# Retention: the products of scores and values as three split passes

## The chip, the cores and the metric

The kernel runs on one core of one Trainium2 chip. The metric is the device time of one execution in microseconds. The core's engines work side by side and meet at semaphores: PE multiplies matrices, with its weight loads (PEld) in a row of their own in the trace; DVE (VectorE) and ACT (ScalarE) do the elementwise work; POOL (GpSimd) sums squares; SP starts the loads from memory.

## The reference

The model has two layers, a retention layer and a window-attention layer, each between two feed-forward blocks, on 256 tokens of 1024 features. The change concerns the retention alone. For each of four heads (keys and queries of 256 features, values of 512), it computes

```python
q = retnet_rotate(q); k = retnet_rotate(k) * (RET_DK ** -0.5)
...
scores = jnp.einsum('bchd,bmhd->bhcm', qc, kc) * decay_mask
inner = jnp.einsum('bhcm,bmhe->bche', scores, vc)
...
out = out * lax.rsqrt(jnp.mean(out * out, axis=-1, keepdims=True) + NORM_EPS)
out = out.reshape(b, s, dv).astype(h.dtype) * jax.nn.silu(g)
return out @ w_out
```

The kernel takes both chunks of 128 tokens at once, with a decay table over all 256 query positions, so that one product of scores and one of values stand for the inner and the cross term.

## The kernel before

All weights come in float32, one *unit* of 128x2048 after the other, into four slots. ACT rounds each unit to its high half (`w_hi`, type float32r, a copy that TensorE reads in one pass), DVE subtracts that from the unit for the low half (`w_lo`), and PE multiplies high by high, high by low and low by high, adding all three up in PSUM. Activations are split in the same way (`h`, `y_t`, `act_t`: high half first, low half behind it). This is what the diff calls a split product. Nearly all PE work of the kernel has this form.

Two products of the retention don't have it: the scores (from `q_rot` and `k_rot`) and the values' product (from `v_nat` and `s_mask`) are plain float32.

A head takes six units, u to u+5: queries, keys, the first half of the gate, two units of values, the second half of the gate. PE's order in one head (`ret_head` at L1434) is fixed by the program: queries (in passes: all high products, then all low ones), keys, first gate half, first value unit, scores (L1454 to L1460), second value unit, second gate half (in passes), values' product (L1465 to L1472), and on to the next head. The two heads of a loop round are `ret_head(0, i)` and `ret_head(1, i)`. Queries, keys and gate halves share PSUM banks 0 to 3 with the values; bank 4 holds scores, banks 5 and 6 the values' product.

DVE's order in one head (`ret_head` at L915): add the two halves of the queries (`add_halves(0)`), rotate them (`rotate`, L927), split a weight unit, add and rotate the keys, normalize the head before (`norm_y`, L983: the root over nine short steps, then two products over 128x1024), split, store, `add_halves(2)`, `scale_gate(2)`, split two units, **mask the scores** with the decay (L962 to L965), split(u+8), `add_halves(3)`, scale, split(u+9). Head 0 has the scaled rotation tables in place of the head before. ACT's order (`ret_head` at L458): `lo_half(0)`, split, `lo_half(1)`, split, `lo_half(2)`, split, store of the head before, split, copy of the values to `v_nat` (L490), gate, split, `lo_half(3)`, split, gate, squares of the values' product for the norm.

Four waits of PE matter here: for `add_halves(2)` ahead of the second gate half; for the rotated keys (`rot_ready`) ahead of the scores; for `v_copied`, `masked` and `y_done` ahead of the values' product; and for `add_halves(3)` (`pair_free`, L1438) ahead of the next head, whose queries go to the banks that `add_halves(3)` reads. After the last head the same wait stands ahead of the output projection (L1505).

Of the kernel before, what the change touches and what calls it, by code (L numbers as in the profile page):

```python
# [123 lines left out]
def trunk(nc, x_t, gains, w_in, w_out, w_ret, w_ret_out, w_kv, w_q, w_o, rot, decay, rope, head_gains,  # L124
# [16 lines left out]
    v_nat = at("v_nat", [P, 2, DV], F32, big + 36864)  # L141
# [14 lines left out]
    s_mask = at("s_mask", [P, 384], F32, aux + 8192)  # L156
    r_head = at("r_head", [P, T], F32, aux + 9728)
# [12 lines left out]
    y_sq = at("y_sq", [P, 4, T], F32, misc + 4096)  # L170
    rope_raw = at("rope_raw", [P, 2, 2, HD], F32, misc)
    gain_raw = at("gain_raw", [P, 2, 2, HD], F32, misc + 1024)
    tmp = at("tmp", [P, 2, 1024], F32, misc + 8192)
    q_t = [at(f"q_t{c}", [P, 4, T], F32, (big + 12288, misc + 8192)[c]) for c in range(2)]
# [47 lines left out]
    rot_ready, v_copied = sem("rot_ready"), sem("v_copied")  # L222
# [47 lines left out]
    with nc.Block() as block:  # L270
# [57 lines left out]
        def _(act):  # L328
# [129 lines left out]
            def ret_head(c):  # L458
# [19 lines left out]

                lo_half(0)
                split(u + 4)  # L480
                lo_half(1)
                split(u + 5)
                lo_half(2)
# [164 lines left out]
        def _(dve):  # L648
# [266 lines left out]
            def ret_head(c):  # L915
# [21 lines left out]

                def scale_gate(j):
                    nc.vector.tensor_tensor(t2[j % 2], t2[j % 2], same(r_row[:], 2), ALU.mult).then_inc(g_scaled, 1)

                add_halves(0)
                if c:
                    rotate(0, q_rot, q_cs)
                    split(u + 4)
                    add_halves(1)
                    rotate(1, k_rot, ret_cs)
                    norm_y(c - 1)
                    split(u + 5)
                    store_y(c - 1)
                else:  # L950
                    scaled_tables()
                    add_halves(1)
                    rotate(0, q_rot, q_cs)
                    rotate(1, k_rot, ret_cs)
                    split(u + 4)
                    split(u + 5)
# [7 lines left out]
                nc.vector.tensor_tensor(s_mask[:, T:T + P], ps[:, 4, T:T + P], decay_s[:, c, 0:P],  # L964
                                        ALU.mult).then_inc(masked, 1)  # L965
# [17 lines left out]
            def norm_y(c):  # L983
# [7 lines left out]
                rsqrt(n_v[:], n_t[:], r_head[:])  # L991
                chain.step(nc.vector.tensor_tensor(y_f[:].rearrange("p (b a) n -> p b a n", b=2),
# [24 lines left out]
            def retention():  # L1017
                for c in range(HEADS_R):
                    ret_head(c)
                last_head_sum()  # L1020
                norm_y(HEADS_R - 1)
                store_y(HEADS_R - 1)
                u = FIRST["ret_out", 0]
                for d in range(DT - 2):
                    out_evac(RET, d, (u + 4 + d,), 1.0, bank=d)
                out_evac(RET, 6, (), 1.0, bank=6)
                out_evac(RET, 7, (u + 10, u + 11), 1.0, bank=7)
# [189 lines left out]
        def _(pe):  # L1217
# [216 lines left out]
            def ret_head(hh, i):  # L1434
# [11 lines left out]
                for part in range(2):  # L1446
# [7 lines left out]
                    if part == 0:  # L1454
                        pe.wait_ge(rot_ready, 2 * c + 2)
                        for kb in range(2):
                            for e in range(2):
                                last = matmul(ps[:, 4, T * kb:T + P * kb], k_rot[:, e, kb * P:(kb + 1) * P],
                                              q_rot[:, e, kb * P:T], e == 0, e == 1)
# [6 lines left out]
                pe.wait_ge(masked, c + 1)  # L1466
                pe.wait_ge(y_done, c + 1)
                for e in range(4):
                    o = ps[:, 5 + e // 2, T * (e % 2):T * (e % 2 + 1)]
                    matmul(o, v_nat[:, 0, e * P:(e + 1) * P], s_mask[:, 0:T], True, False)  # L1470
                    last = matmul(o[:, P:T], v_nat[:, 1, e * P:(e + 1) * P], s_mask[:, T:T + P], False, True)
# [317 lines left out]
```

## Time and profile before

| | before |
|---|---|
| median of 3 runs | 1015.37 us (1015.3 to 1015.57) |
| profiled execution, its own time | 1015.4 us |
| its span, first to last instruction | 1013.6 us |
| PE busy | 1009.5 us (100% of the span) |
| PEld busy | 886.5 us (87%) |
| DVE busy | 786.3 us (78%) |
| ACT busy | 497.2 us (49%) |
| POOL busy | 101.4 us (10%) |
| DMA queue 1, share of 16 engines | 50.9% |
| granted TensorE clock, mean | 1.0 |

A row of the timeline gives the start in us from the span's start, the duration in us, engine, line, operation, what it writes and reads, its shape and a count; a note in square brackets is idle time of that engine just before it and what ended it. Rows of one kind in sequence are merged into one, whose duration reaches from the first start to the last end, and whose shape is that of the first. All matmuls are issued by a helper at L1219, so they are told apart by their tiles. Matmul records overlap, so a matmul's price is read from start to start, not from its duration. A float32 product leaves two matmul records, a float32r one leaves one.

### The profile page before, as it was taken

The numbers are of one execution on the slowest core, as the hardware profiler recorded it, in microseconds if no ns is written. First come the engines' busy times: TensorE is split into PE (matmuls) and PEld (weight loads), VectorE is DVE, ScalarE is ACT, GpSimd is POOL, SyncE is SP. The second block draws the span as 40 slices with busy tenths as digits, with TensorE's granted clock in tenths as the row PEclk, the third lists the DMA queues.
The fourth block names the chain that finished last, engine by engine and source line by source line (L and its number), as shares of the span: only waits on it lengthen the run. The fifth ranks groups of instructions, "written<-read, shape, count | busy, mean of one in ns | idle before, by whom it ended". The sixth has DMA issues, their size and how long they took to land.

```text
span 1013.6 us, 15818 instructions
## 1 busy us (share of the span) xinstructions
PE 1009.5 (100%) x5916; PEld 886.5 (87%) x5916; DVE 786.3 (78%) x886; ACT 497.2 (49%) x537; POOL 101.4 (10%) x103
## 2 busy tenths in 40 slices
PE   9999999999999999999999999999999999999998
PEld 8888888888888888888888888888897898888888
DVE  7988866797797878777767787787778977977743
ACT  7455435544443354454444454464447944544432
POOL 0000013201101052000013100001220041000000
PEclk9999999999999999999999999999999999999999
DMA  9664456652542454555455645535562344644461
GB/s 348 242 237 177 143 174 218 246 197 104 218 195 97 193 171 173 212 190 180 150 179 199 246 166 201 191 135 172 187 244 115 110 160 188 208 168 166 156 193 64
DMA packets 32295, 185.31 MB, mean 183 GB/s; under 512 B 3840, under 2 KB 6400, under 8 KB 16128
## 3 DMA queue, kind: packets, MB, share of 16 engines
q1 hardware_dynamic: 31968, 184.64, 50.9%
q8 instruction: 23, 0.38, 0.2%
q10 hardware_dynamic: 288, 0.16, 0.1%
q14 instruction: 16, 0.13, 0.0%
HBM read 183.73 MB, written 1.05 MB: 182 GB/s over the span
## 4 chain that ended last, share of the span: by engine, by line
PE 100%; DVE 0%; issue 0%; DVEq 0%
PE ps L1219 99%; PE ps L1585 1%; PE ps L1552 0%; PE ps L1544 0%; DVE x L841 0%; DVE ones L1125 0%; DVEq L1126 0%
## 5 line engine op out<-in xcount | busy, mean ns | idle before, releaser
L1219 PE MATMUL ps<-h,w_hi 128*128 128x512 f32 x1664 | 556.1, 393 | 0.0
L1219 PE MATMUL ps<-h,w_lo 128*128 128x256 f32 x1664 | 430.8, 279 | 0.0
L658 DVE TENSOR_TENSOR w_lo<-stage,w_hi 128x2048 fp32r<-128x2048 f32 (+1 forms) x190 | 398.2, 2105 | 29.3 <-ACT w_hi L339 29.1
L1219 PEld LDWEIGHTS ps<-h,w_hi 128*128 128x128 f32 x1664 | 310.1, 188 | 66.9 <-DVE w_lo L658 0.2
L339 ACT ACTIVATE w_hi<-stage 128x2048 fp32r<-128x2048 f32 (+1 forms) x190 | 326.7, 1727 | 5.6 <-PE ps L1219 4.7
L1219 PEld LDWEIGHTS ps<-h,w_lo 128*128 128x128 f32 x1664 | 302.1, 189 | 3.5
L1219 PE MATMUL ps<-act_t,w_hi 128*128 128x512 f32 (+1 forms) x726 | 240.0, 386 | 0.0
L1219 PE MATMUL ps<-act_t,w_lo 128*128 128x256 f32 x704 | 190.1, 279 | 0.0
L1219 PEld LDWEIGHTS ps<-act_t,w_hi 128*128 128x128 f32 x726 | 134.4, 188 | 28.4
L371 ACT ACTIVATE tmp<-ps 128x1024 f32<-128x1024 f32 x44 | 45.1, 1026 | 189.2 <-PE ps L1219 189.2
L1219 PEld LDWEIGHTS ps<-act_t,w_lo 128*128 128x128 f32 x704 | 130.4, 189 | 0.3
L740 DVE TENSOR_TENSOR tmp<-ps,tmp 128x1024 f32<-128x1024 f32 x44 | 53.8, 1223 | 68.4 <-ACT tmp L371 68.4
L404 ACT ACTIVATE tmp<-ps 128x256 f32<-128x256 f32 x39 | 14.8, 380 | 118.9 <-PE ps L1219 118.9
L1219 PE MATMUL ps<-w_hi,h 128*128 128x512 f32 x192 | 60.3, 395 | 0.0
L786 DVE SCALAR_TENSOR_TENSOR tmp<-ps,tmp 128x256 f32<-128x256 f32 x39 | 16.4, 421 | 53.9 <-ACT tmp L404 53.9
L376 ACT ACTIVATE tmp<-tmp 128x512 f32<-128x512 f32 x44 | 27.9, 633 | 61.9 <-DVE tmp L746 61.9
L746 DVE TENSOR_TENSOR tmp<-tmp,r_row 128x1024 f32<-128x1024 f32 x44 | 53.9, 1225 | 1.5
L1166 POOL TENSOR_TENSOR sq_sum<-x 128x256 f32<-128x256 f32 x5 | 3.1, 614 | 479.2 <-DVE x L788 416.2
L1175 POOL TENSOR_TENSOR sq_sum<-sq_sum,sq 128x256 f32<-128x256 f32 x31 | 45.3, 1461 | 2.4
L1219 PE MATMUL ps<-y_t,w_hi 128*128 128x512 f32 x128 | 43.3, 392 | 0.0
L1219 PEld LDWEIGHTS ps<-w_hi,h 128*128 128x128 f32 x192 | 35.1, 188 | 7.8 <-issue 0.7
L715 DVE SCALAR_TENSOR_TENSOR h<-x,gain,h 128x256 fp32r<-128x256 f32 (+1 forms) x48 | 32.5, 677 | 10.2 <-ACT h L350 10.2
(172 smaller groups left out, 746.9 us busy)
## 6 DMA issues: line engine op xcount, KB each, us to landing
stage<-w_in_dram SPq DMA_DIRECT2D x85, 1024.0 KB, 4.8
stage<-w_out_dram SPq DMA_DIRECT2D x64, 704.0 KB, 4.0
stage<-w_ret_dram SPq DMA_DIRECT2D x24, 1024.0 KB, 4.9
stage<-w_ret_out_dram SPq DMA_DIRECT2D x8, 1024.0 KB, 4.8
stage<-w_q_dram SPq DMA_DIRECT2D x4, 1024.0 KB, 6.3
stage<-w_o_dram SPq DMA_DIRECT2D x4, 1024.0 KB, 4.9
stage<-w_in_dram SPq DMA_DIRECT2D x8, 256.0 KB, 4.2
stage<-w_in_dram SPq DMA_DIRECT2D x2, 512.0 KB, 6.1
```

The costliest lines, as they stand in the source:

```text
L339: nc.scalar.activation(w_hi[:, s, 0:n], stage[:, s, 0:n], ACT.Copy).then_inc(hi_ready, 1)
L371: nc.scalar.activation(t, ps[:, 4 * (g % 2):4 * (g % 2) + 4, T:2 * T], ACT.Copy).then_inc(in_lo_half, 1)
L376: nc.scalar.activation(tmp[:, g % 2, 0:512], tmp[:, g % 2, 0:512], ACT.Silu).then_inc(in_silu, 1)
L404: nc.scalar.activation(tmp[:, d % 2, 0:T], ps[:, bank, T:2 * T], ACT.Copy, scale=scale).then_inc(out_lo_half, 1)
L658: nc.vector.tensor_tensor(w_lo[:, s, 0:n], stage[:, s, 0:n], w_hi[:, s, 0:n].bitcast(F32), ALU.subtract).then_inc(lo_ready, 1)
L715: nc.vector.scalar_tensor_tensor(h[:, ds(d + per * i, 1), T:2 * T], x[:, ds(d + per * i, 1), :], gain[:, ds(m * DT + d + per * i, 1)], h[: ...
L740: nc.vector.tensor_tensor(t, ps[:, 4 * (g % 2):4 * (g % 2) + 4, 0:T], t, ALU.add).then_inc(in_free, 1)
L746: nc.vector.tensor_tensor(t, t, same(r_row[:], 4), ALU.mult).then_inc(in_scaled, 1)
L786: chain.step(nc.vector.scalar_tensor_tensor(t, ps[:, bank, 0:T], scale, t, ALU.mult, ALU.add))
L1175: nc.gpsimd.tensor_tensor(sq_sum[:], sq_sum[:], sq[:], ALU.add).then_inc(sum_added, 1)
L1219: return nc.tensor.matmul(out_, w, x_, start=start, stop=stop)
L1585: last = nc.tensor.transpose(ps[:, P_T_BANKS[e][r], q * P:(q + 1) * P], s[:, h0 + head, kb * P:(kb + 1) * P], ident[:])
```

## The change

The scores and the values' product become split products. DVE and ACT make the halves:

- ACT rounds the rotated queries and keys to `rot_hi` (`rotated_hi`), DVE subtracts to `rot_lo` (`rotated_lo`), which takes the place of `q_rot` and `k_rot`.
- DVE keeps the masked scores in `s_mask`, rounds them to `s_hi` and subtracts to `s_lo`; `masked` is signalled after `s_lo`.
- ACT's copy of the values (`v_nat`) is now rounded to float32r, and DVE subtracts it from PSUM to `v_lo` (new signal `v_split`), behind `masked` and ahead of split(u+8).
- `norm_y` is cut in two: `head_norm` (sum and root) and `norm_y` (the two products), with `rotated_lo(1)` between them. In head 0, split(u+4) moves ahead of the keys' rotation.
- PE runs three matmuls for each one, waits for `rot_lo_ready` ahead of the scores, and for `v_split` too ahead of the values' product. The scores move behind the second value unit in the heads with `hh == 0` (heads 0 and 2); in heads 1 and 3 they stay behind the first, since the condition is `part == 1 - hh`.

```diff
@@ ACT, ret_head
+                def rotated_hi(j):
+
+                    act.wait_ge(rot_ready, 2 * c + j + 1)
+                    act.wait_ge(sum_added, added_for(RET) + c)
+                    nc.scalar.activation(rot_hi[j][:], (q_rot, k_rot)[j][:], ACT.Copy).then_inc(rot_hi_ready, 1)
+
                 lo_half(0)
                 split(u + 4)
+                if c:
+                    rotated_hi(0)
                 lo_half(1)
                 split(u + 5)
-                lo_half(2)
+                if c:
+                    rotated_hi(1)
+                    lo_half(2)
+                else:
+                    rotated_hi(0)
+                    lo_half(2)
+                    rotated_hi(1)
                 split(u + 6)
@@ DVE, ret_head
+                def rotated_lo(j):
+
+                    dve.wait_ge(rot_hi_ready, 2 * c + j + 1)
+                    nc.vector.tensor_tensor(rot_lo[j][:], (q_rot, k_rot)[j][:], rot_hi[j][:].bitcast(F32),
+                                            ALU.subtract).then_inc(rot_lo_ready, 1)
...
                 if c:
                     rotate(0, q_rot, q_cs)
                     split(u + 4)
+                    rotated_lo(0)
                     add_halves(1)
                     rotate(1, k_rot, ret_cs)
+                    head_norm(c - 1)
+                    rotated_lo(1)
                     norm_y(c - 1)
...
                     rotate(0, q_rot, q_cs)
+                    split(u + 4)
                     rotate(1, k_rot, ret_cs)
-                    split(u + 4)
+                    rotated_lo(0)
+                    rotated_lo(1)
                     split(u + 5)
...
-                nc.vector.tensor_tensor(s_mask[:, T:T + P], ps[:, 4, T:T + P], decay_s[:, c, 0:P],
-                                        ALU.mult).then_inc(masked, 1)
+                chain.step(nc.vector.tensor_tensor(s_mask[:, T:T + P], ps[:, 4, T:T + P], decay_s[:, c, 0:P], ALU.mult))
+                chain.step(nc.vector.tensor_scalar(s_hi[:], s_mask[:], 1.0, None, ALU.mult))
+                nc.vector.tensor_tensor(s_lo[:], s_mask[:], s_hi[:].bitcast(F32), ALU.subtract).then_inc(masked, 1)
+
+                dve.wait_ge(v_copied, c + 1)
+                nc.vector.tensor_tensor(v_lo, ps[:, 2:4, :], v_nat[:].bitcast(F32), ALU.subtract).then_inc(v_split, 1)
                 split(u + 8)
@@ PE, ret_head
-                    if part == 0:
-                        pe.wait_ge(rot_ready, 2 * c + 2)
+                    if part == 1 - hh:
+                        pe.wait_ge(rot_lo_ready, 2 * c + 2)
                         for kb in range(2):
                             for e in range(2):
-                                last = matmul(ps[:, 4, T * kb:T + P * kb], k_rot[:, e, kb * P:(kb + 1) * P],
-                                              q_rot[:, e, kb * P:T], e == 0, e == 1)
+                                out_, keys_, queries = ps[:, 4, T * kb:T + P * kb], slice(kb * P, (kb + 1) * P), slice(kb * P, T)
+                                matmul(out_, rot_hi[1][:, e, keys_], rot_hi[0][:, e, queries], e == 0, False)
+                                matmul(out_, rot_hi[1][:, e, keys_], rot_lo[0][:, e, queries], False, False)
+                                last = matmul(out_, rot_lo[1][:, e, keys_], rot_hi[0][:, e, queries], False, e == 1)
                         last.then_inc(score_done, 1)
...
+                pe.wait_ge(v_split, c + 1)
                 pe.wait_ge(y_done, c + 1)
                 for e in range(4):
-                    o = ps[:, 5 + e // 2, T * (e % 2):T * (e % 2 + 1)]
-                    matmul(o, v_nat[:, 0, e * P:(e + 1) * P], s_mask[:, 0:T], True, False)
-                    last = matmul(o[:, P:T], v_nat[:, 1, e * P:(e + 1) * P], s_mask[:, T:T + P], False, True)
+                    o, cols = ps[:, 5 + e // 2, T * (e % 2):T * (e % 2 + 1)], slice(e * P, (e + 1) * P)
+                    for kb in range(2):
+                        out_, keys_ = (o, slice(0, T)) if kb == 0 else (o[:, P:T], slice(T, T + P))
+                        matmul(out_, v_nat[:, kb, cols], s_hi[:, keys_], kb == 0, False)
+                        matmul(out_, v_nat[:, kb, cols], s_lo[:, keys_], False, False)
+                        last = matmul(out_, v_lo[:, kb, cols], s_hi[:, keys_], False, kb == 1)
                 last.then_inc(pv_done, 1)
```

## Rows read from the trace of the kernel before

**Rows 1.** Page, part 4: the chain that ended last, by line.

```profile
PE ps L1219 99%; PE ps L1585 1%; PE ps L1552 0%; PE ps L1544 0%; DVE x L841 0%; DVE ones L1125 0%; DVEq L1126 0%
```

**Rows 2.** Timeline of PE in head 1: start us, duration us, what.

```profile
249.34 0.39 PE L1219 MATMUL ps<-w_lo,h 128*128 128x512 f32 x1
249.56 1.47 PE L1219 MATMUL ps<-q_rot,k_rot 128*128 128x256 f32 x8
250.79 0.48 PE L1219 MATMUL ps<-w_hi,h 128*128 128x512 f32 x1
...
259.99 2.08 PE L1219 MATMUL ps<-h,w_lo 128*128 128x256 f32 x16
261.90 2.78 PE L1219 MATMUL ps<-s_mask,v_nat 128*128 128x256 f32 x16
264.44 0.47 PE L1219 MATMUL ps<-h,w_hi 128*128 128x512 f32 x1
```

**Rows 3.** Timeline of PE and PEld around four products with two columns each.

```profile
575.94 0.50 PE L1219 MATMUL ps<-ones,sq_all 128*128 128x2 f32 x4
575.94 0.41 PEld L1219 LDWEIGHTS ps<-ones,sq_all 128*128 128x128 f32 x3
576.27 0.19 PEld L1219 LDWEIGHTS ps<-h,w_hi 128*128 128x128 f32 x1
...
576.38 0.19 PEld L1219 LDWEIGHTS ps<-h,w_lo 128*128 128x128 f32 x1
```

**Rows 4.** Timeline of DVE in head 1.

```profile
239.37 0.69 DVE L924 TENSOR_TENSOR tmp<-ps,tmp 128x512 f32<-128x512 f32 x1 [0.60 <-ACT tmp L470]
...
247.20 1.23 DVE L992 TENSOR_TENSOR y_f<-ps,r_head 128x1024 f32<-128x1024 f32 x1
...
253.79 0.69 DVE L939 TENSOR_TENSOR tmp<-tmp,r_row 128x512 f32<-128x512 f32 x1
254.40 4.49 DVE L658 TENSOR_TENSOR w_lo<-stage,w_hi 128x2048 fp32r<-128x2048 f32 x2
258.81 0.42 DVE L963 TENSOR_TENSOR s_mask<-ps,decay_s 128x256 f32<-128x256 f32 x1
259.14 0.28 DVE L964 TENSOR_TENSOR s_mask<-ps,decay_s 128x128 f32<-128x128 f32 x1
...
262.73 0.69 DVE L924 TENSOR_TENSOR tmp<-ps,tmp 128x512 f32<-128x512 f32 x1 [0.49 <-ACT tmp L470]
```

**Rows 5.** Timeline of DVE and of PE in head 0.

```profile
210.72 4.49 DVE L658 TENSOR_TENSOR w_lo<-stage,w_hi 128x2048 fp32r<-128x2048 f32 x2
...
216.46 4.49 DVE L658 TENSOR_TENSOR w_lo<-stage,w_hi 128x2048 fp32r<-128x2048 f32 x2
220.86 0.41 DVE L963 TENSOR_TENSOR s_mask<-ps,decay_s 128x256 f32<-128x256 f32 x1
...
224.51 2.78 PE L1219 MATMUL ps<-s_mask,v_nat 128*128 128x256 f32 x16
227.05 1.18 PE L1219 MATMUL ps<-h,w_hi 128*128 128x512 f32 x4
```

**Rows 6.** Groups by line and shape: busy us, mean ns of one, idle before.

```profile
L757 DVE TENSOR_TENSOR act_t<-tmp,act_t 128x512 fp32r<-128x512 f32 x16 | 11.1, 693 | 0.5
L755 DVE TENSOR_SCALAR act_t<-tmp 128x512 fp32r<-128x512 f32 x16 | 6.8, 427 | 0.6
L740 DVE TENSOR_TENSOR tmp<-ps,tmp 128x1024 f32<-128x1024 f32 x44 | 53.8, 1223 | 68.4 <-ACT tmp L371 68.4
L621 ACT ACTIVATE w_hi<-stage 128x512 fp32r<-128x512 f32 x8 | 5.0, 631 | 0.6 <-DMA stage<-w_in_dram 0.6
```

**Rows 7.** Timeline of ACT in head 1.

```profile
244.28 0.60 ACT L470 ACTIVATE tmp<-ps 128x512 f32<-128x512 f32 x1 [3.14 <-PE ps L1219]
...
262.10 0.60 ACT L470 ACTIVATE tmp<-ps 128x512 f32<-128x512 f32 x1 [2.19 <-PE ps L1219]
```

**Rows 8.** Timeline of DVE after the last head: the last head's norm begins.

```profile
345.36 0.42 DVE L988 TENSOR_SCALAR n_v<-ps 128x256 f32<-128x256 f32 x1 [1.90 <-PE ps L1219]
```

More of the change, by code:

```diff
@@ L140, in trunk @@
     k_rot = at("k_rot", [P, 2, T], F32, big + 34816)
-    v_nat = at("v_nat", [P, 2, DV], F32, big + 36864)
+    rot_lo = [at(f"rot_lo{j}", [P, 2, T], F32R, big + 32768 + 2048 * j) for j in range(2)]
+    v_nat = at("v_nat", [P, 2, DV], F32R, big + 36864)
     gate = at("gate", [P, 4, T], F32, big + 40960)
@@ L156, in trunk @@
     s_mask = at("s_mask", [P, 384], F32, aux + 8192)
+    s_lo = at("s_lo", [P, 384], F32R, aux + 8192)
+    s_hi = at("s_hi", [P, 384], F32R, aux + 14848)
     r_head = at("r_head", [P, T], F32, aux + 9728)
@@ L170, in trunk @@
     y_sq = at("y_sq", [P, 4, T], F32, misc + 4096)
+    rot_hi = [at(f"rot_hi{j}", [P, 2, T], F32R, misc + 4096 + 2048 * j) for j in range(2)]
     rope_raw = at("rope_raw", [P, 2, 2, HD], F32, misc)
@@ L173, in trunk @@
     tmp = at("tmp", [P, 2, 1024], F32, misc + 8192)
+    v_lo = at("v_lo", [P, 2, 1024], F32R, misc + 8192)[:, :, 1024 - DV:1024]
     q_t = [at(f"q_t{c}", [P, 4, T], F32, (big + 12288, misc + 8192)[c]) for c in range(2)]
@@ L221, in trunk @@
     pair_lo_half, pair_free = sem("pair_lo_half"), sem("pair_free")
-    rot_ready, v_copied = sem("rot_ready"), sem("v_copied")
+    rot_ready, v_copied, v_split = sem("rot_ready"), sem("v_copied"), sem("v_split")
+    rot_hi_ready, rot_lo_ready = sem("rot_hi_ready"), sem("rot_lo_ready")
     score_done, masked, pv_done = sem("score_done"), sem("masked"), sem("pv_done")
@@ L981, in last_head_sum, with head_norm @@
                                         ALU.subtract).then_inc(sum_added, 1)
-            def norm_y(c):
+            def head_norm(c):
                 n = sums_before(RET) + 1 + c + 1
@@ L991, in norm_y @@
                 rsqrt(n_v[:], n_t[:], r_head[:])
+            def norm_y(c):
                 chain.step(nc.vector.tensor_tensor(y_f[:].rearrange("p (b a) n -> p b a n", b=2),
@@ L1020, in retention @@
                 last_head_sum()
+                head_norm(HEADS_R - 1)
                 norm_y(HEADS_R - 1)
```

## The prediction, made before the changed kernel ran

> **What bounds the kernel now.** First the page's busy shares and its chain: PE is busy throughout, and 99% of the chain that ended last is matmuls [rows 1]. No other engine stands on it, so a change counts in two ways only: what it adds to or takes from PE's own stream, and whether it makes PE wait where it doesn't now. Then PE's timeline of one head, for the price of the products to be replaced [rows 2], the weight loads, for the price of the passes that replace them [rows 3], and DVE's timeline of the same head [rows 4], since new DVE steps have to be done before PE may go on. I work on head 1; heads 2 and 3 repeat its pattern, one every 264.44 - 227.05 = 37.39 us [rows 2, 5]. Head 0 is worked out apart [rows 5]. The granted clock is 1.0 throughout.
>
> **PE's own price.** The scores of a head start at 249.56, the record after them at 250.79, and that record lasts 0.48 instead of 0.39 [rows 2]: it begins about 0.08 before it really streams. So the scores cost 1.31 us, and the values' product by the same reading 264.44 + 0.08 - 261.90 = 2.62. These are 8 records (two for each of 4 products) and 16, half of them with 256 columns and half with 128.
>
> The change makes 12 and 24 single records of them, again half and half. A float32r pass with 256 columns takes (261.90 - 259.99)/16 = 0.12 us [rows 2]. No float32r pass with 128 columns is in the trace. What bounds it from below is its weight load, since every pass loads its own 128x128 weights. Rows 3 isolate that price: behind products of two columns, which stream next to nothing, the loads come at 575.94, 576.27 (three later) and 576.38, so 0.11 us each, the float32r load of `w_hi` among them. From above, the float32 pair of records over 128 columns bounds it at twice 0.11 = 0.22: the two loads that it needs. I take 0.11, as streaming 128 columns should take about half of the 256-column pass, 0.06, and hides beneath the load. The scores then cost 6 x 0.12 + 6 x 0.11 = 1.38 (+0.07) and the values' product 2.76 (+0.14). Three passes instead of float32 gain nothing here, they lose **0.21 us a head**, 0.84 in all; with 0.22 for each of the 18 narrow passes of a head it would be 1.98 more, 2.19 a head.
>
> The Trainium skill speaks against the change at this point too: "TensorE: Matmul & The Clock Gate", section "LDWEIGHTS (loading the stationary operand)", puts a load at its columns over 1.2 GHz, an estimate of 107 ns for 128 columns. By that rule the sum would be the one above; the trace agrees with 110 ns. "FP8 and Floating Point Precision", section "TensorE Precision Notes", counts true float32 as four passes; by that rule alone three passes would cost three quarters.
>
> **DVE's price, and where it lands.** Per head DVE gets five new steps, ACT two.
>
> - *Rounding copies on ACT* (`rotated_hi`), 0.63 each [rows 6]: hidden. ACT idles 3.14 us ahead of `lo_half(2)` [rows 7], waiting for PE, and likewise ahead of `lo_half(1)`. Uncovered they would cost 0.6 each. The rounded copy of the values costs what the plain copy cost.
> - *rotated_lo(0)*, 0.69 [rows 6], in heads 1 to 3: hidden in the 0.60 us for which DVE waits ahead of `add_halves(1)` [rows 4] and in the overlap of DVE's instructions.
> - *rotated_lo(1)*: not hidden. It stands between the root and the first product of the norm (247.20), and from there to the mask at 258.81 DVE doesn't idle. An independent step of 128x512 delays its follower by 254.40 - 253.79 = 0.61 [rows 4]. The mask begins at 259.42. For PE's scores it is in time: 247.9 against 249.56.
> - *The chain behind the mask.* The two masks take 0.33 to the second's start and 0.28 (until 260.03). A dependent step follows 0.03 later (262.10 + 0.60 on ACT, 262.73 on DVE [rows 4, 7]). `s_hi` over 384 columns lies between the 0.28 of the second mask (128 columns) and the 0.43 of a rounding step over 512 [rows 6], I take 0.36: until 260.42. `s_lo` between 0.42 and 0.69, I take 0.56: until 261.01. `v_lo` doesn't depend on it and starts 0.08 ahead of its end, as the split at 254.40 does; 1.22 for 128x1024 out of PSUM [rows 6]: **until 262.15**.
> - PE is ready for the values' product at 261.90 + 0.07 = 261.97. The product's first load can go at 262.18 and it streams 0.11 later, at 262.29: **PE waits 0.32**. Ahead of it nothing else of PE can go, as its matmuls are in order.
> - *Behind `v_lo`*: split(u+8), whose high half ACT has ready, until 264.36 (2.29, of two at 4.49 with 0.09 of overlap), `add_halves(3)` from 264.28 to 264.97. This is the second gate: PE's next head writes the banks that `add_halves(3)` reads. Before, it was done at 263.42, a microsecond ahead of 264.52. Now the next head starts at 264.97 + 0.03 + 0.11 = 265.11. PE, coming from 262.29 + 2.76 = 265.05, waits another 0.06.
>
> So a head of the pattern ends at 265.11 instead of 264.52: **+0.59**. Note that this number hangs on DVE's chain alone: any price of the narrow pass from 0.11 downwards gives the same end, since `add_halves(3)` is then the later one. From the mask's start it is 2.73 us to the end of `v_lo` and 2.82 on to that of `add_halves(3)`.
>
> Head 0: DVE works without a gap from 210.72 to the mask at 220.86 [rows 5]. Both `rotated_lo` delay it (0.69, as the second waits for ACT's 0.63 behind the keys' rotation, and 0.61): mask at 222.16, `add_halves(3)` at 222.16 + 2.73 + 2.82 = 227.71, the next head at 227.85 instead of 227.05 + 0.08: **+0.72**.
>
> **Moves.** split(u+4) ahead of the keys' rotation in head 0 is wanted by PE later than before the move: free. The scores behind the second value unit (heads 0 and 2) cost PE the same there; in head 0 they need `rotated_lo(1)`. The keys' rotation ended just ahead of 210.72; with a split (2.2) ahead of it and two `rotated_lo` (0.69 each) behind it that is 214.3, and the first value unit ends at 224.51 - (261.90 - 249.56) = 212.2. The old place would wait 2.1 us, the new one doesn't. In head 2 either place is done 3 us or more ahead of the mask: nothing. The cut of `norm_y` moves nothing else. No DMA and no queue of SP or POOL is touched; ACT's squares wait for a gate step that DVE now scales later, so POOL's sum of a head starts later; the next head's first unit hides it, uncovered it would cost under 1 us. **After the last head**, DVE's chain is late by the same amount, but the norm there starts only after 1.90 us of waiting for PE's sum [rows 8]: absorbed; ahead of the projection stands the same wait for `add_halves(3)`, counted as head 3's +0.59. DVE carries no delay from head to head, as it waits for PE's first unit ahead of `add_halves(0)`.
>
> **Sum.** 0.72 + 3 x 0.59 = +2.5 us on the profiled execution's own 1015.4, which is the median of the runs (1015.37) as well: **1017.9 us**. DVE's sizes may be off by 0.2 a head in either direction: 1017.0 to 1018.8. About 0.2% (2 us) is what a measurement of this kernel can tell from no change.
>
> **Rivals.**
> 1. *DVE's chain arrives in time* (not slower). Point of decision: the chain from the norm to `v_lo` 0.3 us shorter, and to `add_halves(3)` 0.6 shorter than worked out, for instance if `s_hi` and `s_lo` overlap their neighbours more than the rows show. Then only PE's price is left: +0.84, 1016.2. Against it: the rows show no idle DVE from 247.20 to the mask. Chance 18%.
> 2. *The narrow pass costs 0.22*, as a float32 product does. Then PE is later than DVE everywhere: 4 x 2.19 = +8.8, 1024.2. For it: no row shows the pass. Against: a single record needs a single load. Chance 8%.
> 3. *Three passes cost three quarters of float32*, as if only the columns streamed counted: 0.25 x (1.31 + 2.62) = 0.98 a head saved, 3.9 in all, 1011.5; and it needs rival 1 to the full, or `add_halves(3)` still sets 1017.9. Against it: the loads [rows 3] let a narrow pass go no faster than 0.11. Chance 5%. The count of passes in "FP8 and Floating Point Precision" of the Trainium skill, above, would have it so.
> 4. *The change doesn't do what it says*: heads 1 and 3 keep their scores where they were. That changes no time by the sum above, so it has no case of its own.
>
> **How the numbers follow.** Forecast 65%, rivals 18, 8 and 5%, 4% unnamed. The forecast's own range is 1017.0 to 1018.8; the range that should hold 8 in 10 takes in rival 1 and leaves out 2 and 3: 1015.6 to 1020.2. Slower by over 0.2% (above 1017.4): four fifths of the forecast, rival 2 and half of the unnamed, 0.62. Within 0.2%: the rest of the forecast, rival 1, 0.32. Faster: rival 3 and little else, 0.06.
>
> **What would show it.** PE should have two new waits a head, of about 0.3 us ahead of the values' product (released by `v_lo`) and under 0.1 ahead of the next head (released by `add_halves(3)`); narrow passes 0.11 apart; the scores 1.38 and the values' product 2.76 long; no wait ahead of the scores; nothing changed outside 205 to 340 us. The prediction is wrong if PE shows no such wait, if the narrow passes come at 0.06 or 0.22, or if ACT's new copies hold up a split or `lo_half`.

## The result and the profile after

The changed kernel takes 1018.29 us (median of 8 runs, 1017.84 to 1019.13), the one before 1015.55 (median of 8, 1015.30 to 1015.81). The ratio is 1.0029, with a 95% interval of 1.002 to 1.0039: slower by 2.74 us, where 2.5 were predicted. The profiled execution took 1017.84 us, the fastest of the eight; its span is 1016.0.

Three lines of the page after: busy time of each engine with its share of the span and its instructions, and the chain that ended last, by engine and by line.

```profile
PE 1010.6 (99%) x5964; PEld 887.9 (87%) x5964; DVE 798.5 (79%) x906; ACT 502.4 (49%) x545; POOL 100.4 (10%) x103
...
PE 87%; DVE 11%; issue 1%; ACT 1%; ACTq 0%; DVEq 0%
PE ps L1258 86%; DVE w_lo L678 4%; DVE tmp L944 1%; DVE rot_a L950 1%; PE ps L1630 1%; DVE v_lo L1000 0%; ACT w_hi L345 0%; DVE y_f L1036 0%; DVE y_f L1030 0%; DVE n_t L690 0%; DVE n_t L691 0%; DVE y_t L1042 0%; DVE rot_lo L961 0%; DVE rot_b L952 0%; DVE tmp L965 0%
```

Busy shares hardly tell the two kernels apart. The chain does. Before, 99% of it was matmuls [rows 1]; now it leaves PE for DVE for 11% of the span. That is 110 us and not what DVE costs: once PE waits for DVE in every head, the chain runs from that wait back through DVE's work of the head, where little is idle, and keeps to PE only for some 8.6 us a head, from the values' product into the next head's first unit (in the first round from 224.70 to 233.26). What the waits cost stands in the view of waits (engine and line, what they waited for, us in total, times, longest):

```profile
PE ps L1258 <- DVE v_lo L1000: 1.3, 4, 0.4
```

One wait a head, behind the step that makes the low half of the values. Here is PE's timeline in head 1 (start, duration, what; in brackets the idle time before it and what ended it), first the scores, then the values' product:

```profile
249.93 0.28 PE L1258 MATMUL ps<-rot_hi,rot_hi 128*128 128x256 f32 x1
...
250.40 0.28 PE L1258 MATMUL ps<-rot_lo,rot_hi 128*128 128x256 f32 x1
250.52 0.28 PE L1258 MATMUL ps<-rot_hi,rot_lo 128*128 128x256 f32 x1
...
251.04 0.27 PE L1258 MATMUL ps<-rot_lo,rot_hi 128*128 128x128 f32 x1
251.15 0.28 PE L1258 MATMUL ps<-rot_hi,rot_lo 128*128 128x128 f32 x1
251.26 0.68 PE L1258 MATMUL ps<-w_hi,h 128*128 128x512 f32 x2
...
261.34 1.12 PE L1258 MATMUL ps<-h,w_lo 128*128 128x256 f32 x8
262.76 0.36 PE L1258 MATMUL ps<-s_hi,v_nat 128*128 128x256 f32 x1 [0.30 <-DVE v_lo L1000]
262.95 0.28 PE L1258 MATMUL ps<-s_lo,v_nat 128*128 128x256 f32 x1
...
265.55 0.47 PE L1258 MATMUL ps<-h,w_hi 128*128 128x512 f32 x1
```

Wide passes (256 columns) come 0.12 us apart, narrow ones (128) 0.11, though they stream half the columns. Between the last pass of the gate (its record begins at 262.18) and the first of the values' product lie 0.58 us from start to start (0.72 in head 0), where 0.12 is the pitch without a wait.

DVE's timeline of the same head shows why:

```profile
247.57 0.69 DVE L961 TENSOR_TENSOR rot_lo<-k_rot,rot_hi 128x512 fp32r<-128x512 f32 x1
248.18 1.22 DVE L1030 TENSOR_TENSOR y_f<-ps,r_head 128x1024 f32<-128x1024 f32 x1
...
255.37 4.49 DVE L678 TENSOR_TENSOR w_lo<-stage,w_hi 128x2048 fp32r<-128x2048 f32 x2
259.77 0.42 DVE L994 TENSOR_TENSOR s_mask<-ps,decay_s 128x256 f32<-128x256 f32 x1
260.11 0.28 DVE L995 TENSOR_TENSOR s_mask<-ps,decay_s 128x128 f32<-128x128 f32 x1
260.42 0.36 DVE L996 TENSOR_SCALAR s_hi<-s_mask 128x384 fp32r<-128x384 f32 x1
260.81 0.56 DVE L997 TENSOR_TENSOR s_lo<-s_mask,s_hi 128x384 fp32r<-128x384 f32 x1
261.29 1.22 DVE L1000 TENSOR_TENSOR v_lo<-ps,v_nat 128x1024 fp32r<-128x1024 f32 x1
262.42 2.28 DVE L678 TENSOR_TENSOR w_lo<-stage,w_hi 128x2048 fp32r<-128x2048 f32 x1
264.62 0.68 DVE L944 TENSOR_TENSOR tmp<-ps,tmp 128x512 f32<-128x512 f32 x1
...
265.95 2.28 DVE L678 TENSOR_TENSOR w_lo<-stage,w_hi 128x2048 fp32r<-128x2048 f32 x1
```

No step from 247.57 on has idle time before it. `v_lo` ends at 262.51, when PE has been ready for 0.2 us, and `add_halves(3)` at 265.30, a quarter of a microsecond ahead of the next head's first product.

To compare the heads as a whole I use one stretch in every kernel: from the first sum of squares (in head 0's second unit) to the first product of the output projection. It is 142.49 us before and 145.42 after, +2.93: 0.69 in each of heads 1 to 3, 0.86 in head 0. Every later stretch is the same to 0.05 us. The first 24 us differ by up to 1.0 us between the profiled runs of this document, whatever the kernel; in these two they happened to be 0.44 shorter after than before.

### The profile page after: what moved, and what is told of

Read it like the earlier page. It is cut to its first block, busy times and chain, and to the rows that moved or that the text cites. A ratio compares the mean times of both kernels' runs of the same rounds, so it can differ in the third digit from the quotient of the medians.

```text
span 1016.0 us, 15958 instructions
## 1 busy us (share of the span) xinstructions
PE 1010.6 (99%) x5964; PEld 887.9 (87%) x5964; DVE 798.5 (79%) x906; ACT 502.4 (49%) x545; POOL 100.4 (10%) x103
## 4 chain that ended last, share of the span: by engine, by line
PE 87%; DVE 11%; issue 1%; ACT 1%; ACTq 0%; DVEq 0%
PE ps L1258 86%; DVE w_lo L678 4%; DVE tmp L944 1%; DVE rot_a L950 1%; PE ps L1630 1%; DVE v_lo L1000 0%; ACT w_hi L345 0%; DVE y_f L1036 0%; DVE y_f L1030 0%; DVE n_t L690 0%; DVE n_t L691 0%; DVE y_t L1042 0%; DVE rot_lo L961 0%; DVE rot_b L952 0%; DVE tmp L965 0%
## 5 line engine op out<-in xcount | busy, mean ns | idle before, releaser
L1258 PEld LDWEIGHTS ps<-w_hi,h 128*128 128x128 f32 x192 | 35.2, 188 | 7.8 <-issue 0.7
```

The lines of the kernel that those rows point to most:

```text
L1258: return nc.tensor.matmul(out_, w, x_, start=start, stop=stop)
```

## The experiments

The theory that the prediction states is called "waits" below: the passes cost PE 0.2 us a head, and the rest is PE waiting for DVE's chain. Its rivals are that the passes themselves are what costs ("passes"), or that DVE's added work delays everything wherever it stands ("DVE load").

**DVE's new steps earlier.** The order of the splits on DVE is changed, nothing else:

```diff
                 split(u + 6)
-                split(u + 7)
... (mask, s_hi, s_lo, v_lo)
-                split(u + 8)
+                split(u + 7)
                 add_halves(3)
                 scale_gate(3)
+                split(u + 8)
                 split(u + 9)
```

> The changed kernel with DVE's order alone changed: mask, s_hi, s_lo and v_lo go ahead of split(u+7) instead of behind it, and add_halves(3) ahead of split(u+8). Theory 'waits' (DVE's chain from the mask over v_lo to add_halves(3) ends too late for PE, and that is what most of the loss is): v_lo ends some 2 us earlier, PE waits at neither place, and only the price of the passes is left, which the changed kernel's trace shows as 0.08 (scores) and 0.16 (values' product) a head: +1.0 us on before, about 1016.5. Theory 'passes' (the loss is the passes themselves, the waits are hidden by something else): the time stays at about 1018.3. Theory 'DVE load' (any DVE work added in this stage costs, wherever it stands): 1018.3 as well, as the work is the same.

Measured: 1017.61 us (1016.71 to 1018.11), ratio 1.002 (1.0011 to 1.0029). By the time, neither. The trace parts it in two. PE in head 1, ahead of the values' product:

```profile
261.82 1.24 PE L1258 MATMUL ps<-h,w_lo 128*128 128x256 f32 x9
262.90 0.28 PE L1258 MATMUL ps<-s_hi,v_nat 128*128 128x256 f32 x1
```

The wait is gone (0.12 from the last pass, as any other), and the stretch of the heads grew by 1.16 instead of 2.93: that is "waits". Of the 1.16, 0.66 are the passes, as the two kernels of the next experiment show. Some 0.35 are a wait that no theory had: in each of heads 1 to 3 PE takes the sum of the squares of the head before, and POOL has it late. PE in head 2's second unit:

```profile
272.51 0.28 PE L1258 MATMUL ps<-h,w_lo 128*128 128x256 f32 x1
272.66 0.49 PE L1258 MATMUL ps<-sq_parts,ones 128*128 128x512 f32 x1
272.99 0.40 PE L1258 MATMUL ps<-h,w_hi 128*128 128x512 f32 x1
```

From start to start these are 0.14 and 0.33, where the changed kernel has 0.12 and 0.24. This wait comes back larger in a kernel below. The last 0.15 stay open.

Another 0.99 came new behind the last head, where DVE now had two splits, 4.49 us, between `scale_gate(3)` and the last sum of squares. PE around that sum:

```profile
346.45 0.28 PE L1258 MATMUL ps<-y_t,w_lo 128*128 128x256 f32 x1
346.78 0.50 PE L1258 MATMUL ps<-sq_parts,ones 128*128 128x512 f32 x1
```

It waits some 0.2 for the sum (346.45 to 346.78, where 0.12 is the pitch), and from here to the end of the output projection the pairs of matmuls came 0.353 us apart instead of 0.347, at a granted clock of 1.00 in both kernels. That makes the other 0.8; what widens the pairs, this run doesn't show.

**One product at a time.** Two kernels make one of the two products in passes and leave the other as it was, without its DVE and ACT steps. The first:

```diff
-                        matmul(out_, v_nat[:, kb, cols], s_hi[:, keys_], kb == 0, False)
-                        matmul(out_, v_nat[:, kb, cols], s_lo[:, keys_], False, False)
-                        last = matmul(out_, v_lo[:, kb, cols], s_hi[:, keys_], False, kb == 1)
+                        last = matmul(out_, v_nat[:, kb, cols], s_mask[:, keys_], kb == 0, kb == 1)
```

> Only the scores are a split product; the values' product is float32 again, so s_hi, s_lo, v_lo and the wait for v_split are gone, while rot_hi, rot_lo and the moved scores stay. Theory 'waits': the mask comes 0.6 us later than before, which DVE has to spare without the chain behind it; only the passes' 0.08 a head: +0.3, 1015.9. Theory 'passes': their share by passes, 12 of 36, of the 2.7 us: +0.9, 1016.4. Theory 'DVE load': its share by the added work (1.4 of 3.7 us a head), +1.0, 1016.5.

Measured: 1015.77 us (1015.26 to 1016.18), ratio 1.0003 (0.9994 to 1.0012); stretch +0.13. The interval of the time holds all three expected values; the stretch decides. The second is the kernel before, with its scores and their place, and splits the mask and the values (the edit is against the kernel before):

```diff
-                    matmul(o, v_nat[:, 0, e * P:(e + 1) * P], s_mask[:, 0:T], True, False)
-                    last = matmul(o[:, P:T], v_nat[:, 1, e * P:(e + 1) * P], s_mask[:, T:T + P], False, True)
...
+                        matmul(out_, v_nat[:, kb, cols], s_hi[:, keys_], kb == 0, False)
+                        matmul(out_, v_nat[:, kb, cols], s_lo[:, keys_], False, False)
+                        last = matmul(out_, v_lo[:, kb, cols], s_hi[:, keys_], False, kb == 1)
```

> The kernel before with the values' product alone split: s_hi, s_lo and v_lo are there, rotated halves are not, the scores are float32 and behind the first value unit in every head. Theory 'waits': without rotated_lo(1) the mask stands where it stood before, v_lo in head 1 ends at 258.81 + 2.73 = 261.54 and add_halves(3) at 264.36, against 261.9 and 264.7 at which PE comes; the waits are all but gone and 0.16 a head is left, +0.7, 1016.2. Theory 'passes': 24 of 36 of the 2.7 us, +1.8, 1017.3. Theory 'DVE load': 2.2 of 3.7 us, +1.6, 1017.1.

Measured: 1016.01 us (1015.33 to 1016.46), ratio 1.0004 (0.9995 to 1.0013); stretch +0.53. The halves come to 0.66 together, the whole to 2.93: the costs don't add up, so they aren't a price per product. In neither half does PE wait ahead of the values' product (0.12 from start to start in all eight heads). It takes both: the scores' half delays the mask by 0.60, the values' half lengthens the chain behind it, and only together do they reach past PE. This speaks against "passes" and against "DVE load". And since neither half waits, their 0.13 and 0.53 are what the passes cost PE: 0.03 and 0.13 a head, 0.17 together.

**`v_lo` twice.** The step on which PE waits is issued a second time, which lengthens DVE's chain by about 1.2 us and adds nothing to PE:

```diff
+                chain.step(nc.vector.tensor_tensor(v_lo, ps[:, 2:4, :], v_nat[:].bitcast(F32), ALU.subtract))
                 nc.vector.tensor_tensor(v_lo, ps[:, 2:4, :], v_nat[:].bitcast(F32), ALU.subtract).then_inc(v_split, 1)
```

> The changed kernel with the subtraction v_lo done twice, one after the other, in each head: 1.22 + 0.03 us more in the chain ahead of v_split. Theory 'waits': DVE's chain sets both gates of PE, so all of it is paid, 4 x 1.25 = +5.0 on the changed kernel, 1023.3, with PE's wait for v_lo at about 1.5 us a head instead of 0.3. Theory 'passes': DVE isn't on the path, 1018.3. Theory 'DVE load': paid in part, by the busy share of DVE in the stage (0.83): about +4, 1022.4.

Measured: 1025.71 us (four runs: 1023.62, 1025.02, 1026.41, 1029.63), ratio 1.0104 (1.0081 to 1.0127). The waits of the profiled run, and three stretches behind head 0's wait (us, busy time and count of PE, PEld, DVE, ACT and POOL, granted clock, DMA share, GB/s):

```profile
PE ps L1259 <- DVE v_lo L1001: 6.4, 4, 1.7
```

```profile
226.20:228.00 1.80, 1.80 (x15) 1.80 (x16) 1.80 (x1) 0.74 (x1) 0.00 (x0) 1.00 0.21 87
228.10:229.70 1.60, 1.60 (x10) 1.60 (x9) 1.57 (x4) 0.20 (x1) 0.00 (x0) 0.50 0.64 82
229.90:232.00 2.10, 2.10 (x8) 1.67 (x7) 1.77 (x1) 1.15 (x2) 0.88 (x1) 0.63 0.81 343
```

The waits went from 1.3 to 6.4 us, 1.27 more for each head, as "waits" has it. The time is 2.4 above what it expected for a reason that none of the theories held: PE, idle for 1.7 us, was granted half its clock a little later (0.50, so 1.2 GHz instead of 2.4) and ran at it for the rest of the values' product, which took 3.57 us instead of 2.77, and into the next head. It happened in heads 0 and 3 of the profiled run; in heads 1 and 2 PE was idle for 1.6 us, as in head 3, and the clock stayed at 1.00. The one run with a mean clock of 1.000 took 1023.62, near the 1023.3 expected.

**The reorder without the last head.** To see whether the 0.99 of the first experiment (0.97 in the expectation) belongs to the last head's splits, heads 0 to 2 get the new order and head 3 keeps that of the change:

```diff
-                split(u + 7)
+                if c == HEADS_R - 1:
+                    split(u + 7)
...
-                split(u + 8)
+                split(u + 7 if c < HEADS_R - 1 else u + 8)
                 add_halves(3)
                 scale_gate(3)
+                if c < HEADS_R - 1:
+                    split(u + 8)
                 split(u + 9)
```

> The change with its DVE steps reordered (mask, s_hi, s_lo and v_lo ahead of split(u+7); add_halves(3) and scale_gate(3) ahead of split(u+8)) in heads 0 to 2 only; the last head keeps the order of the change. In the run with all four heads reordered, the stretch of the heads grew by 1.16 us instead of 2.93, but the stretches of the last head's sum and of the output projection behind it by 0.97. Theory 'waits' (PE loses what it waits for DVE, and the price of its passes): three heads gain 0.42 each as there, the last loses 0.69 as in the change, and nothing comes new behind it: +1.6 on before, 1017.1. Rival 'the projection' (the 0.97 behind the last head belongs to any reorder, or to the run, not to the place of the last head's splits): 1018.0, with matmuls of the output projection again 0.352 instead of 0.347 apart per pair.

Measured: 1016.88 us (1016.75 to 1017.56) against 1015.67, ratio 1.0012 (1.0003 to 1.0021). The stretch of the heads is +1.74 (expected 1.6), the stretches behind it are those of the kernel before to 0.05, the projection's pairs 0.347 apart. Ahead of the values' product PE waits in the last head alone:

```profile
337.76 0.64 PE L1261 MATMUL ps<-h,w_lo 128*128 128x256 f32 x4
338.62 0.36 PE L1261 MATMUL ps<-s_hi,v_nat 128*128 128x256 f32 x1 [0.22 <-DVE v_lo L1001]
```

So the change's loss of 2.74 is down to 1.21 by the order of a few steps on DVE. (The stretch is that of the profiled run, 1017.56, the slowest of the eleven; 0.43 of what it has over the kernel before lies in the first 24 us.) The time agrees with "waits", 1017.1, and leaves the rival, 1018.0, outside its interval.

**Two waits fewer.** The gap of 0.58 ahead of the values' product was 0.10 longer than DVE's chain explains. PE waits there for four semaphores, of which two are implied by a third:

```diff
-                pe.wait_ge(v_copied, c + 1)
-                pe.wait_ge(masked, c + 1)
                 pe.wait_ge(v_split, c + 1)
```

> The change without PE's waits for the mask and for the copy of the values ahead of the values' product; v_lo, for which PE still waits, comes behind both on DVE, so nothing else differs. In the trace of the change PE works off several wait records of about 0.05 to 0.1 us one after the other after v_lo has ended, so its gap there is 0.58 instead of the 0.38 worked out. If each record costs its time after the release, the gap shrinks by 0.1 to 0.2 us a head. Theory 'two gates': add_halves(3), done at 265.30, then holds the next head back instead, so at most 0.1 us in all is gained: 1018.2. Rival 'first gate alone': 4 x 0.2 = 0.8 is gained, 1017.5. If the records cost nothing, the gap stays 0.58 and the time 1018.3.

Measured: 1018.44 us (1017.70 to 1018.74), ratio 1.0027 (1.0016 to 1.0039): no gain. In head 1:

```profile
262.24 0.76 PE L1258 MATMUL ps<-h,w_lo 128*128 128x256 f32 x5
263.09 0.39 PE L1258 MATMUL ps<-s_hi,v_nat 128*128 128x256 f32 x1
263.31 0.28 PE L1258 MATMUL ps<-s_lo,v_nat 128*128 128x256 f32 x1
```

The gap is 0.37 from start to start instead of 0.58, so two waits that had nothing left to wait for cost 0.2 us. And from here to the next head's first product it is now 2.98 instead of 2.78: in head 1 `add_halves(3)` takes back all of it. In the other heads it takes back a part: the stretch of the heads is 145.14 instead of 145.42, so 0.28 is gained in the trace, where "two gates" had 0.1 at most and its rival 0.8. "Two gates" holds in kind, and its size was too small; the medians can't tell 0.3 from nothing. (In the Trainium skill, "Perfetto Trace Analysis", section "Identifying Dependency Chains" says that waits for several engines may become instructions of their own ahead of the waiting one; what one of them costs, this run shows.)

**The scores at their old place.** All heads take their scores behind the first value unit:

```diff
-                    if part == 1 - hh:
+                    if part == 0:
```

> The change with the scores of every head behind its first value unit, so heads 0 and 2 get back their old place. The prediction has it that in head 0 rotated_lo(1) isn't done there: in the trace of the change it ends at 213.85 and the first value unit at about 212.1, so PE should wait 1.9 us ahead of the scores of head 0; that delay takes away the gap of 0.7 ahead of the values' product (v_lo is done by then), so head 0 costs 1.3 more; head 2 the same as now: 1019.6. Rival 'the move does nothing' (rotated_lo(1) is in time, or the wait is hidden by later ones): 1018.3.

Measured: 1020.3 us (1019.53 to 1021.66), ratio 1.0048 (1.0034 to 1.0061). The wait is there, PE in head 0:

```profile
211.87 0.39 PE L1258 MATMUL ps<-w_lo,h 128*128 128x512 f32 x1
214.25 0.55 PE L1258 MATMUL ps<-rot_hi,rot_hi 128*128 128x256 f32 x1 [2.00 <-DVE rot_lo L961]
```

From start to start it is 2.39 instead of 0.23: a wait of 2.16, where 1.9 were expected and the prediction had 2.1. Head 2 pays nothing. The clock adds its share in the profiled run; the stretches around the wait:

```profile
211.50:214.00 2.50, 0.76 (x4) 0.29 (x2) 2.43 (x6) 1.15 (x2) 0.00 (x0) 1.00 0.74 226
...
214.30:216.80 2.50, 2.50 (x12) 2.50 (x13) 2.50 (x2) 2.50 (x2) 0.00 (x0) 0.50 0.35 147
```

Behind the idle 2 us the scores ran at 0.50 and took 2.59 us instead of 1.33. Two of the five runs, the profiled one among them, have a mean clock of 0.998 and took 1021.4 and 1021.7; the three with 1.000 took 1019.53 to 1020.30, where 1019.6 was expected.

**Passes where they pay.** From start to start, a product of 128 columns (narrow) costs 0.33 in three passes and, in the trace before, 0.22 in float32; one of 256 (wide) 0.36 and 0.44. So in the mixed kernel only the wide ones are split, with DVE's order of the run that leaves out the last head:

```diff
                             for e in range(2):
...
+                                if kb:
+                                    last = matmul(out_, k_rot[:, e, keys_], q_rot[:, e, queries], e == 0, e == 1)
+                                    continue
...
+                    matmul(o, v_nat[0][:, cols], s_hi[:, 0:T], True, False)
+                    matmul(o, v_nat[0][:, cols], s_lo[:, 0:T], False, False)
+                    matmul(o, v_lo[:, cols], s_hi[:, 0:T], False, False)
+                    last = matmul(o[:, P:T], v_nat[1][:, cols], s_mask[:, T:T + P], False, True)
```

> Three passes only for the products with 256 columns (first block of keys), float32 as before for those with 128 columns, and DVE's order of the run with heads 0 to 2 reordered. k_lo, s_hi, s_lo and v_lo are cut to what the wide products need, so DVE's steps get shorter. Theory 'weight loads' (a narrow pass costs 0.11, as much as its load, so a narrow product costs 0.33 in passes and 0.22 in float32, while a wide one costs 0.36 against 0.44): a head's PE stream gets 6 x 0.08 = 0.45 shorter than before, DVE is in time in heads 0 to 2 and at most 0.3 late in the last: -1.5 to -1.8, 1013.9. Rival 'passes never gain' (a wide product in passes costs what float32 costs): 1015.6. Rival 'DVE load' (heads are held back by DVE in any order): 1016.5 or more.

Measured: 1015.37 us (1015.06 to 1015.95) against 1015.67, ratio 0.9997 (0.9988 to 1.0006). By the time alone that is the rival "passes never gain"; the trace says otherwise. From start to start the scores take 1.08 instead of 1.22 before, the values' product 2.24 instead of 2.54, exactly the 0.15 and 0.30 expected, and PE waits neither ahead of the values' product nor ahead of the next head. Yet the stretch of the heads is shorter by 0.23 only. DVE and POOL behind head 1, and PE's next head:

```profile
264.01 2.28 DVE L681 TENSOR_TENSOR w_lo<-stage,w_hi 128x2048 fp32r<-128x2048 f32 x1
266.21 3.38 DVE L681 TENSOR_TENSOR w_lo<-stage,w_hi 128x2048 fp32r<-128x2048 f32 x1
```

```profile
265.95 1.48 POOL L1250 TENSOR_TENSOR y_sq<-y_sq 128x512 f32<-128x512 f32 x1 [31.96 <-ACT y_sq L522]
267.52 2.66 POOL L1254 TENSOR_TENSOR sq_all<-y_sq 128x256 f32<-128x256 f32 x1
...
270.72 0.74 POOL L1235 TENSOR_TENSOR sq_parts<-sq_all,sq_parts 128x256 fp32r<-128x256 f32 x1
```

```profile
271.04 0.28 PE L1265 MATMUL ps<-h,w_lo 128*128 128x256 f32 x1
271.59 0.49 PE L1265 MATMUL ps<-sq_parts,ones 128*128 128x512 f32 x1 [0.28 <-POOL sq_parts L1235]
```

PE waits for POOL's sum of the head's squares. POOL's first two steps take 1.48 and 2.66; in the changed kernel one split of DVE stood beside the first of them, until 268.23, and none beside the second, and they took

```profile
267.69 1.69 POOL L1243 TENSOR_TENSOR y_sq<-y_sq 128x512 f32<-128x512 f32 x1 [34.29 <-ACT y_sq L519]
269.46 0.74 POOL L1247 TENSOR_TENSOR sq_all<-y_sq 128x256 f32<-128x256 f32 x1
```

Here DVE's two splits take 5.58, from 264.01 to 269.59, instead of the 4.49 of [rows 4]. The two engines hold each other up, and by the rows they do it in turns. POOL's first step ends 1.15 us after the split beside which it began: 266.29 to 267.44 here, 268.23 to 269.38 in the changed kernel, 266.82 to 267.97 before. The second split ends 2.15 after that step, at 269.59, and POOL's second step, 0.74 long when alone, ends 0.59 after that split, at 270.18. So it is the second step that is late, behind a whole split; the first isn't slower. The Trainium skill, "GPSIMD Engine Reference", section "Specifications", has GpSimd share its SBUF interfaces with VectorE and collide with instructions of two SBUF inputs. A split, of `stage` and `w_hi`, is such an instruction, and the rows agree.

**The sum later.** DVE reads that sum at 279.84, 8 us after PE has made it. PE may therefore take it later:

```diff
-                    if k == 2 and sum_after is not None:
+                    if k == 5 and sum_after is not None:
```

> The mixed kernel (three passes for the products with 256 columns, float32 for those with 128, DVE reordered in heads 0 to 2) with one more edit: PE takes the sum of a head's squares at the sixth step of the next head's second unit instead of the third, 2.1 us later. In the mixed run the products were 0.146 and 0.296 shorter as worked out, but PE waited 0.44 more ahead of that sum in each of three heads, since POOL, whose first two steps took 1.48 and 2.66 beside two splits of DVE instead of 1.95 and 0.74, had it ready 0.55 late; the stretch of the heads came to -0.23 instead of -1.77. DVE reads the sum only 8 us later. Theory 'POOL beside DVE' (that wait is where the gain went): the stretch is 1.7 to 1.8 shorter than before, 1013.9. Rival 'bound elsewhere' (PE is held back by DVE or ACT a little later in any case): 1015.4, as in the mixed run.

Measured: **1013.97 us** (1013.36 to 1014.72) against 1015.62, ratio 0.9984 (0.9975 to 0.9993): faster than the kernel before by 1.6 us, and than the change by 4. PE has no wait between 205 and 342 us; the sum of the view above:

```profile
272.89 0.28 PE L1265 MATMUL ps<-h,w_lo 128*128 128x256 f32 x1
273.00 0.40 PE L1265 MATMUL ps<-sq_parts,ones 128*128 128x512 f32 x1
```

The heads are 1.66 shorter than before (1.7 to 1.8 expected; counted from a product ahead of the first sum, since that sum has moved), POOL as slow as in the run before (1.50 and 2.66). So POOL beside DVE is where the gain had gone.

**All heads, with the late sum.** The same with DVE's new order in the last head too.

> The same with DVE reordered in all four heads. In the first reordered run of the change the stretch behind the last head was 0.97 longer: PE waited 0.17 more for the last sum, and the output projection's matmuls came 0.352 instead of 0.347 apart per pair. With the last head in the order of the change it was gone. Theory 'last head' (DVE's two splits ahead of the last sum cause it): 0.8 to 1.0 more than the run beside it, 1014.8. Rival 'that run' (the slower spacing was of that one execution; only 0.2 belongs to the order): 1014.0.

Measured: 1014.7 us (1014.06 to 1015.84), ratio 0.9993 (0.9984 to 1.0002), 0.73 above the run beside it. The size is near that of "last head", the way is another one:

```profile
343.80 0.51 PE L1262 MATMUL ps<-sq_parts,ones 128*128 128x512 f32 x1 [0.47 <-DVE sq_parts L1019]
```

PE's stretch up to this sum is 0.63 longer, since the last sum is late behind two splits, and the projection only 0.10, with its pairs 0.347 apart. The wider spacing of the first experiment has not come back, so in the mixed kernel the order doesn't bring it. As the first reordered kernel's median, too, lies some 0.8 above what its waits explain, it was probably more than one execution; its cause stays open.

## Why the prediction was right

- **PE's passes.** By the prediction's reading the scores take 1.33 + 0.06 = 1.39 (its last record begins 0.06 early; predicted 1.38), and the values' product in the runs without a wait 2.70 + 0.06 = 2.76 (predicted 2.76). Read over a whole head, the price is smaller than this reading gives: in the two kernels with one product in passes, neither of which waits, it is 0.03 and 0.13 where 0.07 and 0.14 were summed, 0.17 a head instead of 0.21, since the matmuls behind a float32 product come later by more than the 0.08 taken for it. As DVE's chain sets the end of a head, this changes little in the sum. The narrow pass is 0.11, the distance of the weight loads in [rows 3]: not half of the wide one, nor the 0.22 of the second rival. That it is the load that bounds it, and not another fixed cost of a pass, stays argued, as no run has a pass without a load of its own. The third rival, three quarters of float32, is out for this mix of shapes: the mixed runs show that even a wide product comes down only to 0.36 of 0.44, and a narrow one goes up.
- **DVE's chain.** Head 1 runs 0.37 later on PE than in the trace before (scores at 249.93 against 249.56 [rows 2]). With that shift the prediction's mask start is 259.79 (measured 259.77), its end of `v_lo` 262.52 (262.51), its end of `add_halves(3)` 265.34 (265.30). The middle values chosen for `s_hi` and `s_lo`, 0.36 and 0.56, are the measured ones, in part by luck, as the rows only bounded them. The first rival, a chain that is in time, is out.
- **From DVE's end to PE's start.** This term was too small, and it is the one that made the sum too small. I let PE's load follow 0.03 after `v_lo` and the product stream 0.11 later, 0.14 in all, so that the second pass comes at 0.26. In the trace the first record begins at 0.25 and the second pass comes at 0.45 (262.51 to 262.95). The run with two waits fewer shows what was missing: there the second pass comes at 0.27 (`v_lo` ends at 263.04). So of two waits that are met already each takes PE about 0.1 us, one after the other, once the one that held it is released. Of these 0.19, 0.04 are given back at the start of the head (its first record is 0.41 later than before and its scores 0.37, since the matmuls behind a float32 product come late), and 0.04 at the second gate, which took 0.02 instead of 0.06. So a head costs 0.69 instead of 0.59, head 0 0.86 instead of 0.72, and the four 2.93 instead of 2.5. That the medians differ by 2.74 only, nearer to the forecast than the heads are, is luck: it is within what the first 24 us of a run vary.
- **The second gate.** `add_halves(3)` holds back the next head by 0.02 in one head of four, where 0.06 was predicted, because the first gate grew; so the second of the two waits that the prediction named as its sign is all but absent. That both ends lie close together, so that a gain at the first is lost at the second, is as predicted; the run with two waits fewer shows it in full in head 1 and in part in the others.
- **What was costed at nothing.** `rotated_lo(0)` is hidden: in head 1 `add_halves(1)` follows it without idle time at 239.73, where 239.37 [rows 4] and the 0.37 give 239.74. ACT's rounding copies wait for DVE (1.14 us in the row below), but ACT still idles ahead of the `lo_half` steps (35.2 us in all, 45.0 before), and PE doesn't wait for any of them. The moved scores in heads 0 and 2 cost nothing at their new place; the old place costs head 0 a wait of 2.16 (predicted 2.1). Behind the last head nothing changed, as the norm's wait took up the delay: 1.90 [rows 8] went down to 1.53. ACT's timeline in head 1, and DVE's behind the last head:

```profile
236.83 0.64 ACT L489 ACTIVATE rot_hi<-q_rot 128x512 fp32r<-128x512 f32 x1 [1.14 <-DVE q_rot L954]
```

```profile
347.80 0.42 DVE L1023 TENSOR_SCALAR n_v<-ps 128x256 f32<-128x256 f32 x1 [1.53 <-PE ps L1258]
```

- **What the prediction did not see.** It put POOL's later sum at "uncovered it would cost under 1 us", hidden by the next head's first unit. In the change that held. But the cover was thin: in the mixed run, where POOL stood beside two splits, its sum alone took back over 0.4 us in each of three heads, and in the first reordered kernel 0.1.

## What to carry to other kernels

Splitting a float32 product into passes paid here only where a pass takes longer than the 0.11 us at which weight loads follow one another: 256 columns gained a fifth and 128 columns lost half. Before that, cost the elementwise chain that makes the halves against the engine that waits for it: where DVE has no idle time ahead of the product, every step put in front arrives at PE at its full length; moving independent work of DVE behind the chain gave back more than half of the loss. And when an order on DVE changes, look at what now runs beside POOL, and at who waits for POOL.

## What the hardware showed that was not expected

- Waits that are met already aren't free for PE when it comes to them behind one that held it: two of them cost 0.2 us after its release. In the first reordered kernel, where all of them were met in time, the pitch at this place is 0.12, so they cost nothing.
- PE was granted half its clock (0.50, 1.2 of 2.4 GHz) after it was idle for 1.6 to 1.7 us in two heads of one kernel, but not after 1.6 us in the other two, and after 2.0 us in another kernel: behind the latter the scores took 2.59 us instead of 1.33, so the wait cost more than half as much again. The change's idle times of 0.3 to 0.4 us left the clock at 1.00.
- DVE's splits and POOL's steps hold each other up in turns: beside POOL two splits take 5.58 us instead of 4.49, and POOL's addition of 128x256, which has to wait for the second split, 2.66 instead of 0.74.
